# Attention values with the value rows held stationary, and the first cross heads' projection spread over the cross steps

**Profiler page.** The page is one execution under the profiler, slowest core; times in us unless marked ns, Lnnn a source line. Parts: engine busy times, 40 slices in busy tenths (PEclk is TensorE's granted clock), DMA queues, the critical chain, the costliest instruction groups (busy, mean ns, idle before and its releaser), DMA issues. The chain is left out here.

```text
span 2219.7 us, 36514 instructions
## 1 busy us (share of the span) xinstructions
PE 2156.4 (97%) x13528; PEld 2000.6 (90%) x13528; DVE 1098.3 (49%) x2170; ACT 631.2 (28%) x1562; POOL 941.9 (42%) x1090
## 2 busy tenths in 40 slices
PE   7999999999999999999999999999999999999997
PEld 7989888997999899899898998889989989998996
DVE  4575756336554155235355666553465432451453
ACT  3455464324311011001044554633442100110012
POOL 3312213542455455555442222236235555564554
PEclk9999999999999999999999999999999999999999
DMA  6201022221122112212241000222111212212222
GB/s 219 75 20 30 30 77 86 68 66 39 49 66 66 64 60 66 66 57 66 67 152 39 30 30 30 86 76 86 39 48 59 66 60 64 66 57 66 66 62 90
DMA packets 41892, 144.86 MB, mean 65 GB/s; under 512 B 4784, under 2 KB 5040, under 8 KB 41520
## 3 DMA queue, kind: packets, MB, share of 16 engines
q1 hardware_dynamic: 33792, 118.12, 16.9%
q10 hardware_dynamic: 7984, 25.11, 3.2%
HBM read 133.78 MB, written 9.44 MB: 65 GB/s over the span
## 5 line engine op out<-in xcount | busy, mean ns | idle before, releaser
L779 POOL CAST w_hi<-w_landed_tile 128x1024 fp32r<-128x1024 f32 x216 | 227.5, 1053 | 1241.2 <-PE ps L829 1229.7
L783 POOL TENSOR_TENSOR w_lo<-w_landed_tile,w_hi 128x256 fp32r<-128x256 f32 x864 | 706.6, 848 | 17.3
L829 PE MATMUL ps<-x_turned,w_hi 128*128 128x384 f32 x3072 | 659.4, 335 | 1.9 <-DVE regions L1532 1.9
L829 PE MATMUL ps<-w_hi,x_turned 128*128 128x256 f32 (+1 forms) x2304 | 547.3, 319 | 7.2 <-ACT scratch L1285 7.2
L829 PEld LDWEIGHTS ps<-x_turned,w_hi 128*128 128x128 f32 x3072 | 541.2, 188 | 3.4 <-issue 3.2
L829 PEld LDWEIGHTS ps<-w_hi,x_turned 128*128 128x128 f32 x2304 | 388.1, 191 | 30.0 <-ACT scratch L1285 4.9
L829 PE MATMUL ps<-x_turned,w_lo 128*128 128x384 f32 x1536 | 390.1, 334 | 0.0
L829 PE MATMUL ps<-w_hi,regions 128*128 128x512 f32 (+1 forms) x1312 | 375.0, 369 | 0.3 <-POOL w_lo L783 0.3
L829 PE MATMUL ps<-w_lo,x_turned 128*128 128x256 f32 (+1 forms) x1152 | 357.1, 310 | 0.0
L829 PEld LDWEIGHTS ps<-x_turned,w_lo 128*128 128x128 f32 x1536 | 277.5, 188 | 0.0
L829 PEld LDWEIGHTS ps<-w_hi,regions 128*128 128x128 f32 x1312 | 238.8, 188 | 42.4 <-POOL w_lo L783 0.7
(11 more groups left out here) (93 smaller groups left out, 2052.2 us busy)
## 6 DMA issues: line engine op xcount, KB each, us to landing
w_landed_tile<-weights_dram SPq DMA_DIRECT2D x216, 512.0 KB, 3.5
x_hbm<-x_residual ACTq DMA_DIRECT2D x2, 3072.0 KB, 13.9
x_residual<-x_hbm ACTq DMA_DIRECT2D x4, 1536.0 KB, 8.0
rows<-mem_in_dram ACTq DMA_DIRECT2D x8, 512.0 KB, 4.3
scratch<-mem_in_dram ACTq DMA_DIRECT2D x8, 512.0 KB, 5.0
x_residual<-x_in_dram SPq DMA_DIRECT2D x9, 256.0 KB, 8.5
gain<-gains_dram ACTq DMA_DIRECT2D x3, 512.0 KB, 15.3
out<-x_residual SPq DMA_DIRECT2D x3, 512.0 KB, 4.2
```

The costliest lines, as they stand in the source:

```text
L779: nc.gpsimd.tensor_copy(W_HI[:, s, :], W_IN[:, s, :]).then_inc(w_rounded, 1)
L783: ins = nc.gpsimd.tensor_tensor(W_LO[:, s, c], W_IN[:, s, c], W_HI[:, s, c].bitcast(F32), ALU.subtract)
L829: ins = pe.matmul(dst, lhsT, rhs, start=start, stop=stop, skip_group_check=True)
```

**Timings so far.**

- median of 3 runs: 2221.75 us (2221.06 to 2222.31)
- profiled execution: 2221.51 us, span 2219.7 us
- TensorE matmul busy: 2156.4 us, 97%
- VectorE busy: 1098.3 us, 49%
- ScalarE busy: 631.2 us, 28%
- GpSimd busy: 941.9 us, 42%
- DMA: 144.86 MB, mean 65 GB/s

**Task.**

```python
def token_mixer(h, w_in, sink, g_oa, g_ob, w_out, cos, sin):
    qa, ka, va, qb, kb, vb = jnp.split(h @ w_in, cuts, axis=-1)
    ...
    oa, _ = banded_attention(qa, ka, va, WINDOW_A, S, sink)   # p = exp(s - m); o = (p @ v) / den
    oa = rms_norm(oa.reshape(n, S, D_A), g_oa)
    ...
    ob = dilated_mixture(qb, kb, vb)
    ob = rms_norm(ob.reshape(n, S, D_B), g_ob)
    return jnp.concatenate([oa, ob], axis=-1) @ w_out

def cross_attention(h, mem, g_mem, w_cq, w_ckv, w_co):
    q = (h @ w_cq).reshape(n, S, N_HEADS_X, HEAD_DIM_X)
    k, v = jnp.split(rms_norm(mem, g_mem) @ w_ckv, 2, axis=-1)
    ...
    p = jax.nn.softmax(s, axis=-1)
    o = jnp.einsum('nhqm,nmhd->nqhd', p, v)
    return o.reshape(n, S, D_X) @ w_co

def trunk(x, mem, ...):
    for l in range(DEPTH):
        x = x + token_mixer(rms_norm(x, g_mix[l]), ...)
        x = x + cross_attention(rms_norm(x, g_cross[l]), mem, ...)
        x = x + conv_ffn(rms_norm(x, g_ffn[l]), ...)
    return rms_norm(x, g_final)
```

**Change tried.** In A, B0 and B1 the two roles of the value product are exchanged: the value rows (high and low, 128 columns) are stationary, and the transposed probabilities of two units that share these values move, 256 columns, once for the high and once for the low part. Four units make a group: their probabilities are kept, and one item (`values`) multiplies them all. The result stands head dimension by token, so ScalarE copies it to SBUF (`take`), TensorE turns it back in four 128x128 transposes (`t heads`) through a bank that the other transposes use too, and the copy and the addition of before follow from there. The units of B go in another order (two query tiles, two heads). Loads, scalings and statistics of the memory and normalisations move by some steps. In the cross attention the first heads' outputs are turned into another region, so that this and their projection are spread over the cross steps, both column halves side by side; the last heads' turns but one are spread as well.

```diff
-    for t in range(NT):
-        s0, s1 = stream(t)
-        for n in range(HA if stage == "A" else HB // 2):
-            h = n // 2 + (n % 2) * 4 if stage == "A" else n
-            if stage == "A":
-                out.append((t, h, max(s0, (t - 1) * P), min(s1, (t + 2) * P)))
-            else:
-                out.append((t, h, s0, s1))
+    if stage == "A":
+        for t, n in product(range(NT), range(HA)):
+            s0, s1 = stream(t)
+            out.append((t, n // 2 + (n % 2) * 4, max(s0, (t - 1) * P), min(s1, (t + 2) * P)))
+        return out
+    for t0, m, j, u in product(range(0, NT, 2), range(2), range(2), range(2)):
+        out.append((t0 + j, 2 * m + u) + stream(t0 + j))
...
-            full = ("gather", done[0], done[1] // GROUP[done[0]])
+            full = (done[0], done[1] // GROUP[done[0]])
+            step.append(("take",) + full)
         step += [("softmax",) + u for u in two]
         step += [("t", "probs") + u for u in back]
-        if full:
-            step += [full, ("normalise",) + full[1:]]
-        step += [("exp",) + u for u in two]
-        if two and two[0][0] == "A" and two[1][1] % GROUP["A"] == GROUP["A"] - 1:
-            step.append(("sink", "A", two[1][1] // GROUP["A"]))
-        if full and full[1] == "B1":
-            step.append(("square", "ob1", full[2]))
-        step += [("value",) + u for u in back]
+        exps = [("exp",) + u for u in two]
+        step += (exps[:1] + [("t", "heads") + full] + exps[1:]) if full else exps
+        if two == [("A", 2), ("A", 3)]:
+            step.append(("sink", "A", 0))
+        if last:
+            step += normalised_items(last)
+        last = full
+        if back and back[1][1] % GROUP[back[1][0]] == GROUP[back[1][0]] - 1:
+            step.append(("values", back[1][0], back[1][1] // GROUP[back[1][0]]))
         steps.append(step)
+    steps[-1] += normalised_items(last)
     return steps
+def normalised_items(group):
+    stage, g = group
+    out = [("normalise", stage, g)]
+    if stage == "A" and g + 1 < len(units("A")) // GROUP["A"]:
+        out.append(("sink", "A", g + 1))
+    if stage == "B1" and g % 2:
+        out += [("square", "ob1", g - 1), ("square", "ob1", g)]
+    return out
+def beside(step, side):
+    at = [n for n, it in enumerate(step) if it[:2] == ("t", "heads")] or \
+        [n for n, it in enumerate(step) if it[0] in ("value", "values")] or [len(step)]
+    first = len(side)
+    if at[0] < len(step) and step[at[0]][0] == "t":
+        first = 2 if len(side) > 3 else 1
+    return step[:at[0]] + flat(side[:first]) + step[at[0]:] + flat(side[first:])
...
-    out = [dense[i] + dense[i + 1] for i in range(0, len(dense), 2)]
-    out[2] = [("memload", b, TURNED) for b in range(3)] + out[2]
+    out = [dense[i:i + 2] for i in range(0, len(dense), 2)]
+    out[2].insert(0, [("memload", b, TURNED) for b in range(2)])
     turn = turn_items("out", KD // 2) + turn_items("out", KD // 2 + 1)
     for i, item in enumerate(turn):
-        out[3 + i].insert(1, item)
-    for b in range(3):
-        out[7 + b].append(("scale", "mem", b))
+        out[3 + 2 * i].insert(1, [item])
+    for part in range(4):
+        out[part].append([("rstd", "mem", part)])
+    for b in range(2):
+        out[7 + b].append([("scale", "mem", b)])
     for t in range(NT):
-        out[5 + t].append(("square", "ob0", t))
+        out[5 + t].append([("square", "ob0", t)])
...
-    for c in range(2):
-        for r in range(NT // 2):
-            out += [[("coa", c, r, 0)], [("coa", c, r, 1)]]
-            out[-1] += [("add", "coa", c, 2 * r), ("add", "coa", c, 2 * r + 1)]
+    for r, c in product(range(NT // 2), range(2)):
+        out += [[("coa", c, r, 0)], [("coa", c, r, 1)]]
+        out[-1] += [("add", "coa", c, 2 * r), ("add", "coa", c, 2 * r + 1)]
+    return out
+def beside_cross(q):
+    out = [[] for _ in range(len(units("X")) + 4)]
+    for i, item in enumerate(q):
+        out[i * (2 * NT - 1) // len(q)].append(item)
+    for n, item in zip((11, 12, 13, 14, 15, 16, 17, 18, 20, 21, 23, 24), first_heads_out()):
+        out[n].append(item)
+    for t in range(NT):
+        out[7 + 2 * t].append([("t", "ox", t, 0)])
+    for t in range(NT - 1):
+        out[19 + 2 * t].append([("t", "ox", t, 1)])
...
-    beside = [turn_items("out", 6), turn_items("out", 7) + [("rstd", "ob"), ("unspill", 1), ("memload", 3, TURNED)]]
-    beside += [[turn[2]], [turn[3]], [turn[4], ("scale", "mem", 3)], [turn[5]], [turn[6]], [turn[7]]]
-    items += turn[:2]
-    for step, (k, half) in zip(beside, product(range(KD // 2, KD), range(2))):
+    side = [last[1:] + [("memload", 2, TURNED), ("memload", 3, TURNED)], turn[2:3], turn_items("out", 6)]
+    side += [turn[3:4] + [("scale", "mem", 2)], turn_items("out", 7) + [("rstd", "ob"), ("unspill", 1)]]
+    side += [turn[4:5] + [("scale", "mem", 3)], turn[5:6], []]
+    items += last[:1] + turn[:2]
+    for step, (k, half) in zip(side, product(range(KD // 2, KD), range(2))):
         items += [("out", 0, k, half)]
         if k == KD - 1:
             items += [("add", "out", 0, t) for t in range(3 * half, 3 * half + 3)]
         items += step
-    turn = [[]] + [turn_items("cross", k) for k in range(4)] + [[("part", t) for t in range(NT)]]
-    for step, (k, half) in zip(turn + [[]] * 2, product(range(KD // 2, KD), range(2))):
+    side = [turn[6:7], turn[7:]] + [turn_items("cross", k) for k in range(4)]
+    for k in range(3):
+        side[2 + k] = side[2 + k] + [("part", 2 * k), ("part", 2 * k + 1)]
...
-    items += weave(steps[:2 * NT - 1], q[2 * KD + AHEAD:])
-    items += weave(steps[2 * NT - 1:], [[("t", "ox", t, 0)] for t in range(NT)] + first_heads_out())
-    items += [("t", "ox", t, 1) for t in range(NT)]
+    items += beside_each(steps, beside_cross(q[2 * KD + AHEAD:]))
     for c in range(2):
         for i, (k, half) in enumerate(product(range(HX // 2, HX), range(2))):
             items += [("co", c, k, half)]
+            if not c and not i:
+                items.append(("t", "ox", NT - 1, 1))
...
+    if kind == "values":
+        return [(O_BANK, ("take",) + it[1:])]
...
+        def ox_turned(s, half):
+            if half:
+                return xt[s][:, HX + 2:HX + 4, :]
+            at = 2 * HX * TOK + s * 2 * TOK
+            return R[:, 0, at:at + 2 * TOK].rearrange("p (k n) -> p k n", k=2)
...
+        def pt(stage, s):
+            low = R[:, 1, 0:2048] if stage == "B1" else PL[:, 0:2048]
+            return (low if s else PT[:, :]).rearrange("p (v b n) -> p v b n", v=2, b=4)
+        pt_x = PT[:, :].rearrange("p (i s n) -> p i s n", i=2, s=2)
+        def heads(stage):
+            return SCR[:, 2048:2560] if stage == "B1" else FROWS[:, 2048:2560]
...
+            if what == "heads":
+                return [heads(it[2])[:, v * 256 + n * P:v * 256 + (n + 1) * P] for n, v in product(range(2), range(2))]
...
-            bank = PS[:, out_bank(stage, g), :]
-            if stage == "A":
-                return [bank.rearrange("p (h v s c) -> p h v s c", h=2, v=2, s=2)[:, :, :, s] for s in range(2)]
-            return [bank.rearrange("p (u s c) -> p u s c", u=GROUP[stage], s=2)[:, :, s] for s in range(2)]
+            if stage == "X":
+                bank = PS[:, out_bank(stage, g), :].rearrange("p (u s c) -> p u s c", u=GROUP[stage], s=2)
+                return [bank[:, :, s] for s in range(2)]
+            bank = PS[:, t_bank(("t", "heads", stage, g)), :].rearrange("p (n v s c) -> p n v s c", n=2, v=2, s=2)
+            return [bank[:, :, :, s] for s in range(2)]
...
-                        begin_tile(l * TPL + tile_at[0])
-                        tile_at[0] += 1
-                    slot = (tile_at[0] + 1) % 2
+                        pe.wait_ge(w_split, l * TPL + tile_at[0] + c + 1)
+                    if k == 0 and (r, c) in ((0, 0), (NT // 2 - 1, 1)):
+                        state["begin"] = True
+                    slot = (tile_at[0] + c) % 2
                     for t in (2 * r, 2 * r + 1):
                         if k == 0:
                             free(l, it, t % 2)
                             if c == 0:
                                 pe.wait_ge(lo_done, at(l, ("t", "ox", t, 0)))
-                        ins = acts_first(PS[:, t % 2, :], [xt[s][:, HX + k, t * P:(t + 1) * P] for s in range(2)],
+                        ins = acts_first(PS[:, t % 2, :], [ox_turned(s, 0)[:, k, t * P:(t + 1) * P] for s in range(2)],
                                          slot, slice(k * 512, k * 512 + 512), k == 0, k == 1)
                         if k == 1:
                             ins.then_inc(acc_ready, 1)
+                    if (r, c, k) == (NT // 2 - 1, 1, 1):
+                        tile_at[0] += 2
...
+                elif kind == "values":
+                    _, stage, g = it
+                    t, _, k0, k1 = units(stage)[4 * g]
+                    free(l, it, O_BANK)
+                    if g % 2 == 0 and (stage == "A" or t in (0, SEQ // P)):
```

(111 more changed lines are left out.)

6 lines of the change are left out of this document (2 added, 4 removed).

**Outcome.** The edit saved 1.1% of the run time.

The changed kernel takes 2198.25 us (median of 4 runs, 2197.98 to 2198.54) against 2222.03 us for the kernel before in the same session: ratio 0.9892, 95% interval 0.9878 to 0.9907, 23.8 us faster. The prediction was 2186 us with a range of 2172 to 2204.

The account below looks back on a forecast made before the run. TensorE was taken to bound the attention stages. 64 us less for value products and 17 us of added transposes net 47 us; 47 - 13 (waits) + 2 (cross outputs) = 36 us less, so 2186 us, range 2172 to 2204.

Parts of the forecast that it names:

- The value products: In A, B0 and B1: 1088 matmuls, 135 us of TensorE, become 544 of 256 columns, 71 us: 64 us less.
- The transposes that turn the result back: Four added TensorE transposes in each of 48 groups, 0.35 us per four: 17 us together.
- New waits: New TensorE waits of about 0.2 to 0.3 us per group, 13 us, from ScalarE's copies and VectorE's higher busy share.
- The spread cross outputs: In the cross attention: spreading the outputs takes a few waits from TensorE, an estimated 2 us less.
- The way to a slower kernel: Every group stalls TensorE for a take and a cast, 57 us against 47 saved: about 2232 us; slower had chance 0.03.

**Why the prediction was right, and what was off in its sum.**

The forecast was faster, by 36 us, and the time came 23.8 us lower (2222.03 to 2198.25), within the range. The main cause is the one it named: reversed value products need half as many TensorE matmuls in stages that TensorE bounds. Cutting each new 256-column product into two of 128 columns, which restores the count of before and nothing else of it, raised the time by 49 us to 2247.26, above the kernel before. Of the 23.8 us the reversal keeps 15.5 and the spread cross outputs give 7.9: with the cross attention's old order put back the kernel took 2206.13 us. What kept the gain of the reversal small is one shared PSUM bank: with the new transposes moved to the bank that the products had just left, the kernel took 2182.63 us, 15.6 less. The terms of the sum, one by one (A, B0 and B1 are the three attention stages of a layer; a group is four units of a query tile and a head):

- **The value products, forecast 64 us less, measured 52.** The price of a narrow matmul came from one stretch of eight that took 0.99 us, 0.124 each. Start to start over the whole trace the narrow ones average 0.1125 us, 122 us in all and not 135; the 544 wide ones take 70, as forecast (71). One short stretch that begins and ends at another kind of matmul was taken for the rate. That a 128-column product starts its successor after 0.11 us and a 256-column one after 0.12 is the reason why joining two pays, where each matmul has a weight load of its own, as here (13176 of either after the change). The Trainium skill (TensorE: Matmul & The Clock Gate, section LDWEIGHTS (loading the stationary operand)) gives a weight load of P columns as P / 1.2 ns: an estimate of 107 ns for 128 stationary columns, and the moving columns do not enter it. The 0.11 us between the narrow products here agree with that; no run here changed the stationary width.
- **The transposes that turn the result back, forecast 17 us, measured 21.** The forecast read 0.35 us for four, from the first one's start to the start of the next matmul. That matmul is recorded 0.03 us behind the last transpose and then holds its own successor for 0.20 us and not 0.12. Four transposes and the matmul behind them take 0.555 us, which is 4 x 0.109 and 0.12: four cost 0.44 us, 48 groups 21. The same 0.08 us made the eight narrow products, read right behind such a block, look dearer. Without the shared bank the reversal was worth 52 - 21 = 31 us, not 47; the two runs agree, since 39.0 us below the kernel before (2221.62 to 2182.63) less the 7.9 of the cross attention are 31.
- **New waits, forecast 13 us; the shared bank cost 15.6.** The kind of place was right, the mechanism was not, and that the size came near is luck. The forecast put the waits down to ScalarE's extra copy and to VectorE's rising share of busy time. The copies took ScalarE 28 us, as forecast, but were ready; VectorE was 70% busy in A after the change (77.0 of 109.3 us) and 73% before. It is the order on VectorE: two softmax reductions, sometimes a subtraction for the next values, stand ahead of the subtraction that frees the bank of the probabilities' turn, and the new transposes asked for that bank one piece of side work (0.72 us) later. In B0, where two pieces stand between, most groups do not wait. Putting two pieces there in A and at the start of B1 as well, banks unchanged, brought 2186.36 us. Against the kernel before, the waits of the three stages grew by only 4.0 to 4.4 us per layer, start to start; three stretches at half clock, for which the forecast had no term, took 5 us more. A, with half of the groups, shows what was lost: its value products went from 24.8 to 13.6 us per layer, start to start, and the first layer's stage from 110.3 to 109.3 us, where the bank of its own gives 104.5. The Trainium skill (Perfetto Trace Analysis, section Optimizing Tensor Performance) has the rule: "Independent matmul groups should rotate through different PSUM banks so the ACT/DVE evacuation of one overlaps the next group's matmuls". The runs agree, at 15.6 us, with one addition: rotating through two banks did not help where three turns come in a row.
- **The spread cross outputs, forecast 2 us, measured 7.9.** The forecast argued from TensorE's busy share and did not look at that stage's waits: seven waits of up to 0.8 us between turns that followed each other, 3.5 us in each layer, all removable because other matmuls could stand between them.
- **The way to a slower kernel, a stall for the whole copy and cast in every group (57 us),** did not come. The longest wait, 2 us, came once in a layer, and most of B0's groups had none.

Together: 52 - 21 - 15.6 + 7.9 = 23 us, against 23.8 measured. Errors of opposite sign partly hid each other: 16 us too much for products and transposes, 3 too little for the waits, 6 too little for the cross attention.

What stays open: part of the 15.6 us is clock and not gap. The profile of the change has three stretches of 3.4 us at 1.2 GHz, some 5 us together, two of them 1.1 to 1.4 us after the long gap in A. With a bank of its own for the turn back there are two, none of them in A, and with more side work ahead none at all, though a gap of 1.75 us remained. The mean granted clock of the runs says the same: 0.997 or 0.998 for the kernel before, 0.995 or 0.996 in all four runs of the change, 0.996 or 0.997 with the bank of its own, and with more side work 0.998 in three runs (2186.1 to 2186.5 us) and 0.996 in the fourth (2188.96). One stretch lowers the mean by 0.0008, so every run of the change had some two or three. Which gaps bring the lower clock was not settled: the same wait of 1.5 us in B0 was followed by it in the first layer of the change, and not in the kernel with more side work.

**What to carry to other kernels.**

Price a small matmul by its start-to-start distance over a long stretch, never from one change of kind to the next, and count matmuls, not columns: up to 256 moving columns with 128 stationary ones, each with its own weight load, width was nearly free here. When a change adds a step to a ring of two PSUM banks, look at what stands on the freeing engine ahead of the instruction that frees the bank, and give the step another bank or more work in front before trusting the engine's idle share. Read the waits of every stage that a change touches, also where the busy share says nearly full.

**What the runs showed of the hardware.**

- Half the moving columns save almost no time: with 128 stationary columns, fp32r products of 128 columns start 0.11 us apart and of 256 columns 0.12 us, and 544 more of the narrow ones cost 49 us.
- A change of kind shifts starts and costs nothing by itself: the first 256-column matmul behind four 128x128 transposes starts 0.03 us after the last of them and holds its successor for 0.20 us (0.12 in a run of its kind); together the five take 0.555 us, which is 4 x 0.109 and 0.12.
- The granted clock fell to 0.50 for 3.4 us 1.1 to 1.4 us after TensorE had been idle for 1.86 us in A, in both layers of the change; it did not after a gap of 1.75 us in the kernel with more side work ahead.
